# Second projection: the next norm's sum of squares taken from the raw tile times the final weights

## The diff under test

The final weights are multiplied into the raw tile first (`weigh`), into the buffer of the scaled tile. ScalarE's second sum of squares reads that product, and the square of the first reciprocal root, divided by 1024, goes into the second root as its scale. VectorE makes the residual from the product by one scaling, and the next norm's tile by one scaling with the product of both reciprocal roots and the next weights. The loops of ScalarE and VectorE are reordered: both norms of a tile come in one turn of the loop, `weigh` runs ahead by a tile, and the value copies of ScalarE move up by one turn.

```diff
@@ -2348,6 +2348,7 @@
         stats = nc.alloc_sbuf_tensor_at("norm3_stats", [P, 7, TT], F32,
                                         offset=misc + 2 * LONG * 4 + len(WINDOWS) * PAD * 4)
         totals, rms, rstd = ([stats[:, 2 * i + n, :] for n in range(2)] for i in range(3))
+        rstd_square = stats[:, 6, :]
         flat = m.res[:].rearrange("p t d -> p (t d)")
         raw = flat[:, 0:4 * D].rearrange("p (u s h k c) -> p u s h k c", u=2, s=2, h=2, k=H)
         sums = flat[:, 4 * D:6 * D].rearrange("p (n k c) -> p n k c", n=4, k=H)
@@ -2361,7 +2362,9 @@
         squared = [sem(f"{name}_squared") for name in ("final", "norm3")]
         rms_done = [sem(f"{name}_rms_done") for name in ("final", "norm3")]
         rstd_done = [sem(f"{name}_rstd_done") for name in ("final", "norm3")]
+        square_done = sem("final_rstd_square_done")
         normed = sem("final_normed")
+        weighted = sem("final_weighted")
         scaled_done = sem("norm3_scaled_done")
         turned = sem("norm3_turned")
         hT_high_done = sem("norm3_high_done")
@@ -2578,12 +2581,18 @@
             def square(n, t):
 
                 if n:
-                    act.wait_ge(normed, t + 1)
+                    act.wait_ge(weighted, t + 1)
+                    act.wait_ge(squared[0], t + 1)
+                    source = scaled[t % 2][:]
                 else:
                     act.wait_ge(tile_in[t], 16)
-                nc.scalar.activation(squares[:], m.res[:, t, :], ACT.Square, accum_out=totals[n][:, t:t + 1]).then_inc(squared[n], 1)
+                    source = m.res[:, t, :]
+                nc.scalar.activation(squares[:], source, ACT.Square, accum_out=totals[n][:, t:t + 1]).then_inc(squared[n], 1)
                 act.wait_ge(squared[n], t + 1)
-                nc.scalar.activation(rms[n][:, t:t + 1], totals[n][:, t:t + 1], ACT.Sqrt, bias=m.eps[:], scale=1.0 / D) \
+                if n:
+                    act.wait_ge(square_done, t + 1)
+                scale = rstd_square[:, t:t + 1] if n else 1.0 / D
+                nc.scalar.activation(rms[n][:, t:t + 1], totals[n][:, t:t + 1], ACT.Sqrt, bias=m.eps[:], scale=scale) \
                     .then_inc(rms_done[n], 1)
 
             def value_leaves(t):
@@ -2641,20 +2650,18 @@
                     nc.scalar.activation(into(f, 1, 0), bank(f, "P4"), ACT.Copy,
                                          scale=HEAD ** -0.5 if kind == "k" else 1.0).then_inc(corner_out, 1)
 
-            for t in range(TT + 2):
+            for t in range(TT + 1):
                 if t < TT:
-                    if t >= 2:
-                        act.wait_ge(squared[1], t - 1)
+                    if t:
+                        act.wait_ge(squared[1], t)
                     square(0, t)
-                if 1 <= t <= TT:
-                    act.wait_ge(squared[0], min(t + 1, TT))
-                    square(1, t - 1)
-                if t >= 2:
-                    act.wait_ge(turned, t - 1)
-                    nc.scalar.activation(blocks.tile(blocks.high_part, t - 2), turn_ps(t - 2), ACT.Copy).then_inc(hT_high_done, 1)
-                if 4 <= t < TT:
-                    value_leaves(t - 4)
-            for t in range(4, 6):
+                    square(1, t)
+                if t:
+                    act.wait_ge(turned, t)
+                    nc.scalar.activation(blocks.tile(blocks.high_part, t - 1), turn_ps(t - 1), ACT.Copy).then_inc(hT_high_done, 1)
+                if 3 <= t < TT:
+                    value_leaves(t - 3)
+            for t in range(5, 6):
                 value_leaves(t)
             for n in range(AHEAD):
                 high(n)
@@ -2703,18 +2710,32 @@
                 nc.vector.reciprocal(rstd[n][:, t:t + 1], rms[n][:, t:t + 1]).then_inc(rstd_done[n], 1)
                 dve.wait_ge(rstd_done[n], t + 1)
 
-            def final_norm(t):
+            def weigh(t):
+
                 if t == 0:
                     dve.wait_ge(final_in, 16)
-                inverse(0, t)
-                nc.vector.scalar_tensor_tensor(out=m.res[:, t, :], in0=m.res[:, t, :], scalar=rstd[0][:, t:t + 1],
-                                               in1=final_row, op0=ALU.mult, op1=ALU.mult).then_inc(normed, 1)
-
-            def next_norm(t):
-                inverse(1, t)
+                dve.wait_ge(tile_in[t], 16)
                 if t >= 2:
                     dve.wait_ge(turned, t - 1)
-                nc.vector.scalar_tensor_tensor(out=scaled[t % 2][:], in0=m.res[:, t, :], scalar=rstd[1][:, t:t + 1],
+                nc.vector.tensor_tensor(scaled[t % 2][:], m.res[:, t, :], final_row, ALU.mult).then_inc(weighted, 1)
+
+            def final_norm(t):
+                inverse(0, t)
+                nc.vector.scalar_tensor_tensor(out=rstd_square[:, t:t + 1], in0=rstd[0][:, t:t + 1], scalar=1.0 / D,
+                                               in1=rstd[0][:, t:t + 1], op0=ALU.mult, op1=ALU.mult).then_inc(square_done, 1)
+                dve.wait_ge(weighted, t + 1)
+                nc.vector.tensor_scalar(m.res[:, t, :], scaled[t % 2][:], rstd[0][:, t:t + 1], None, ALU.mult) \
+                    .then_inc(normed, 1)
+
+            def next_norm(t):
+                dve.wait_ge(rms_done[1], t + 1)
+                nc.vector.reciprocal(rstd[1][:, t:t + 1], rms[1][:, t:t + 1]).then_inc(rstd_done[1], 1)
+                dve.wait_ge(rstd_done[1], 2 * t + 1)
+                nc.vector.tensor_tensor(rstd[1][:, t:t + 1], rstd[1][:, t:t + 1], rstd[0][:, t:t + 1], ALU.mult) \
+                    .then_inc(rstd_done[1], 1)
+                dve.wait_ge(rstd_done[1], 2 * t + 2)
+                dve.wait_ge(normed, t + 1)
+                nc.vector.scalar_tensor_tensor(out=scaled[t % 2][:], in0=scaled[t % 2][:], scalar=rstd[1][:, t:t + 1],
                                                in1=gamma_row, op0=ALU.mult, op1=ALU.mult).then_inc(scaled_done, 1)
 
             def leave(t):
@@ -2799,16 +2820,19 @@
 
             early_raw = {name: blocks.raw(given) for name, given in (("T1", B.T1), ("T2", B.T2), ("T3", B.T3), ("T4", B.T4))}
             t1, t2, t3, t4 = (early_raw[name] for name in ("T1", "T2", "T3", "T4"))
-            for t in range(TT + 2):
-                if t < TT:
-                    final_norm(t)
-                if 1 <= t <= TT:
-                    next_norm(t - 1)
-                if t >= 2:
-                    leave(t - 2)
-                if t == TT - 1:
+            for t in range(2):
+                weigh(t)
+            for t in range(TT):
+                final_norm(t)
+                next_norm(t)
+                if t:
+                    leave(t - 1)
+                if 2 <= t + 1 < TT and t:
+                    weigh(t + 1)
+                if t == TT - 2:
                     dve.wait_ge(out_done, TT // 2)
                     whole(t1, 0, 0)
+            leave(TT - 1)
             dve.wait_ge(out_done, TT)
             whole(t3, 0, BANK)
             difference(t1, t3, t1, 2)
```

## The program it belongs to

```python
def rmsnorm(x, g):
    xf = x.astype(jnp.float32)
    y = xf * lax.rsqrt(jnp.mean(xf * xf, axis=-1, keepdims=True) + EPS)
    return (y * g.astype(jnp.float32)).astype(x.dtype)

# first_block ends:
    return rmsnorm(x, final_g)

# second_block, l = 0, begins:
    h = rms_norm(x, norm_mix_pre[l])     # the same formula
    proj = h @ w_in[l]
    q, k, v, u, gates = jnp.split(proj, splits, axis=-1)
...
    x = x + rms_norm(mix, norm_mix_post[l])   # x, the final norm's output, is needed again
```

## Where the time went without the edit

| what | value |
|---|---|
| median of three runs | 2434.15 us (2433.5 to 2434.4) |
| the profiled execution, its own time | 2434.05 us |
| its span in the profile | 2432.3 us |
| TensorE busy | 2310.1 us, 95% of the span |
| VectorE busy | 1758.5 us, 72% |
| ScalarE busy | 1141.5 us, 47% |

### Its profile

One profiled execution on the slowest core, in us unless ns is written; L12 is line 12 of the kernel. 1 busy time (PEld: TensorE's weight loads), 2 busy tenths in 40 slices (PEclk: granted clock), 3 DMA queues, 4 the chain that ended last, 5 costly groups with the idle time before them and its releaser, 6 DMA issues. The chain is left out here.

```text
span 2432.3 us, 28695 instructions
## 1 busy us (share of the span) xinstructions
PE 2310.1 (95%) x10892; PEld 1757.0 (72%) x10892; DVE 1758.5 (72%) x1965; ACT 1141.5 (47%) x1413; POOL 400.7 (16%) x276
## 2 busy tenths in 40 slices
PE   7999999959999999996999999999979999998998
PEld 6776566836666666664878886677868888887887
DVE  5552586368999998886874545745589999887877
ACT  4221123227777777676534436712354444433434
POOL 3110100011322223221030001200123323310000
PEclk8999999969999999998999999999989999999999
DMA  5112033369999999996423324052212322217684
GB/s 170 48 46 70 18 122 136 141 237 336 378 371 371 365 366 372 364 346 220 141 96 113 130 78 148 1 176 102 82 49 87 95 79 87 90 49 247 229 294 156
DMA packets 212722, 426.00 MB, mean 175 GB/s; under 512 B 19479, under 2 KB 124951, under 8 KB 196201
## 3 DMA queue, kind: packets, MB, share of 16 engines
q1 hardware_dynamic: 203368, 407.35, 47.1%
q0 software_dynamic: 9216, 16.81, 3.0%
HBM read 373.48 MB, written 59.76 MB: 178 GB/s over the span
## 5 line engine op out<-in xcount | busy, mean ns | idle before, releaser
L143 PE MATMUL up_ps<-blocks_high,up_operand_high 128*128 128x512 f32 x616 | 240.7, 391 | 3.9 <-PEq L3274 3.9
L145 PE MATMUL up_ps<-blocks_high,up_operand_rest 128*128 128x512 f32 x616 | 240.4, 390 | 0.0
L1524 DVE TENSOR_TENSOR expert_rest<-expert_early_raw,expert_high 128x2048 fp32r<-128x2048 f32 x75 | 170.4, 2289 | 22.1 <-ACT expert_high L1518 21.4
L1961 POOL DMA_INDIRECT mixed_residual<-y_rows,row_ids x32 | 112.3, 3510 | 419.9 <-DVE y_rows L1904 419.9
L1518 ACT ACTIVATE expert_high<-expert_early_raw 128x2048 fp32r<-128x2048 f32 x75 | 143.3, 1913 | 25.7 <-DMA expert_early_raw<-in_w_up_dram 9.8
L1524 DVE TENSOR_TENSOR expert_rest<-expert_raw,expert_high 128x2048 fp32r<-128x2048 f32 x60 | 136.3, 2290 | 20.5 <-ACT expert_high L1518 20.2
L1524 DVE TENSOR_TENSOR expert_rest<-res,expert_high 128x2048 fp32r<-128x2048 f32 x57 | 129.8, 2291 | 21.2 <-ACT expert_high L1518 20.9
L3743 DVE TENSOR_TENSOR up_operand_rest<-res,up_operand_high 128x512 fp32r<-128x512 f32 x152 | 141.2, 940 | 3.4 <-ACT up_operand_high L3699 3.4
L2768 DVE TENSOR_TENSOR second_op_rest<-res,second_op_high 128x512 fp32r<-128x512 f32 x98 | 74.3, 762 | 93.5 <-ACT second_op_high L2605 93.5
L144 PE MATMUL up_ps<-plain_blocks_rest,up_operand_high 128*128 128x512 f32 x352 | 137.9, 392 | 0.0
L143 PEld LDWEIGHTS up_ps<-blocks_high,up_operand_high 128*128 128x128 f32 x616 | 116.2, 189 | 28.5 <-DVE up_operand_rest L3398 4.2
(11 more groups left out here) (497 smaller groups left out, 6097.0 us busy)
## 6 DMA issues: line engine op xcount, KB each, us to landing
expert_early_raw<-in_w_gate_dram SPq DMA_DIRECT2D x27, 1024.0 KB, 25.4
expert_early_raw<-in_w_up_dram SPq DMA_DIRECT2D x24, 1024.0 KB, 23.6
expert_early_raw<-in_w_down_dram SPq DMA_DIRECT2D x24, 1024.0 KB, 26.6
expert_raw<-in_w_down_dram SPq DMA_DIRECT2D x22, 1024.0 KB, 24.8
res<-in_w_up_dram SPq DMA_DIRECT2D x88, 256.0 KB, 4.0
expert_raw<-in_w_up_dram SPq DMA_DIRECT2D x21, 1024.0 KB, 23.8
res<-in_w_gate_dram SPq DMA_DIRECT2D x20, 1024.0 KB, 25.8
res<-gated_products SPq DMA_DIRECT2D x77, 256.0 KB, 3.1
```

The lines of the kernel that those rows point to most:

```text
L143: nc.tensor.matmul(out, w_high, x_high, start=start, stop=False, skip_group_check=goes_on)
L145: return nc.tensor.matmul(out, w_rest, x_high, start=False, stop=stop, skip_group_check=goes_on)
L1524: self.nc.vector.tensor_tensor(self.rest_part[:, s, :], self.raw[n % RAW_SLOTS], self.high_part[:, s, :].bitcast(F32), ALU.subtract).then_ ...
L1961: pool.indirect_dma_start(m.mixed_dram, bass.IndirectOffsetOnAxis(ap=ids, axis=0), y[:, s, :], None, bounds_check=SEQ - 1, oob_is_err=Fals ...
```

## Timing with the edit

About level: a run takes 0.47% more time than it did.

The changed kernel takes 2444.8 us (2442.58 to 2447.02, six runs) against 2433.43 us before: ratio 1.0047, 95% interval 1.0037 to 1.0057, about 11.4 us slower (9.0 to 13.9). Its profiled execution took 2444.72 us, with a span of 2442.9 us.

The account below looks back on a forecast made before the run. The prediction took TensorE as the bound where the change acts. TensorE resuming 6.8 us later at the second block's split gave 2440.9 us, between 2438.0 and 2444.5, with slower at 0.78; with only the earlier start left, 2433.4.

Parts of the forecast that it names:

- Taking the final-weight product off the chain: Start of the stage: the 1.28 us product leaves the chain between the two sums of squares; about 0.8 us earlier.
- one chain of 5.8 us a tile: Later tiles: product 1.2, square and root 1.5, two tiny operations 0.4, scaling 1.28, subtraction 1.23; TensorE takes 6.3.
- The 2.28 us block sum: Last tile: the sum also stands in its chain, so its transpose starts at about 1175.7 us instead of 1171.69.
- The copy ahead of the split: End of the tiles: ScalarE copies value tile 4 first, at 1179.5 instead of 1175.58; last subtraction ends 1182.4 instead of 1175.11.
- The sum stopped there: Second block's split: first half done at about 1205 us instead of 1198.2, TensorE resuming 6.8 us later; predicted 2440.9 us.
- A second step: Time moves at two places only: the stage's start and the second block's split, where TensorE waits 1.05 us at 1198.35.

## Review

### Why the direction was right and the size too small

The prediction was 2440.9 us, 6.8 us more than before, and at most 2444.5; the kernel takes 2444.8, 11.4 us more than before. The main cause is an order on ScalarE: the new loop copies out value tile 4 ahead of splitting the last tile into its rounded part and remainder, and the last transpose stands in the middle of that very product. ScalarE idled 6.24 us there, VectorE 5.79 us behind it, and TensorE 3.73 us where it starts on the second block's split, the parts of the second token block that VectorE makes. With that copy alone put back, and all of the new arithmetic kept, the kernel took 2438.77 us (5.6 over the kernel before beside it); with that copy alone moved ahead in the kernel before, and no new arithmetic, it took 2440.51 us (6.8 over). So the copy is about half of the loss. The other part of what the traces show is VectorE's first sum of token blocks, which now stands in the last tile's chain: with all value copies put back, moving that sum behind the last tile's norms brought the split forward by 2.9 us.

The table sets the traces side by side, in us. The first tile's arrival is the start of ScalarE's first square, the end is ScalarE's last copy of a partial product of the projection, and the last column is worked out from the ratio of the times of all runs.

| kernel | TensorE's wait for the last tile | arrival to the split's start | TensorE's wait at the split | split's start to the end | time over the kernel before |
|---|---|---|---|---|---|
| before | none | 68.0 | 1.05 | 263.15 | |
| changed, first trace | 2.27 | 74.6 | 3.73 | 264.55 | 11.4 |
| changed, second trace | 2.27 | 73.2 | 3.73 | 264.7 | 10.9 |
| changed, copy 4 put back | 2.26 | 72.2 | 1.05 | 263.1 | 5.6 |
| changed, all value copies put back by a turn | 1.96 | 71.8 | 1.05 | 263.1 | 4.4 |
| the same, and the block sum behind the last tile's norms | 0.23 | 68.9 | 1.48 | 263.1 | 2.9 |
| before, copy 4 moved ahead | none | 70.35 | 3.73 | 264.8 | 6.8 |

- *Taking the final-weight product off the chain between the two sums of squares would bring the first tile forward by about 0.8 us.* Right: from the first tile's arrival to its transposes it is 1136.52 - 1130.32 = 6.20 us before and 1136.63 - 1131.51 = 5.12 after. It doesn't show at the end, where TensorE waits for VectorE's split of the second block.
- *Weight product, square, root, scaling and subtraction become one chain of 5.8 us a tile, which TensorE nearly hides.* Right, though the five terms as written add up to 5.6: from the second tile to the seventh the scaled tiles follow one another in 5.6 to 6.0 us, and tile 4 (counted from 0) costs one wait of 1.06 us. The residual's scaling has one tensor input and took 0.75 us, the two-input weight product 1.22. The Trainium skill, "VectorE: DVE Perf Modes", section "The perf-mode tier table", gives fp32 scaling by a scalar a faster mode than fp32 products of two tensors; the two rows agree in direction.
- *The 2.28 us block sum lengthens the last tile's chain, and the last transpose comes 4.0 us later.* Mechanism right, size too large: it came 43.9 us after the first tile's arrival instead of 41.4, 2.5 later. With the copies put back, moving the sum behind the last tile's norms cut TensorE's wait for that tile from 1.96 to 0.23 us.
- *The copy ahead of the split lets the last subtraction end about 7.3 us late, and TensorE resumes 6.8 us later.* The order was right; that the size fits the first trace is luck. Counted from the arrival the subtraction ended 7.2 us later there (1183.48 - 1131.51 = 52.0 against 1175.11 - 1130.32 = 44.8), and TensorE resumed 6.6 us later. But two errors cancelled: the last transpose came 1.5 us sooner than forecast, and behind TensorE's wait of 2.27 us for it the granted clock fell (0.72 over 1174 to 1180 us), which the forecast leaves out. The eight transposes took 1.97 us instead of 1.09, and copy 4 came 49.2 us after the arrival. In the second trace, where the clock stayed at 1.00 behind the same wait, copy 4 came at 47.7, the subtraction ended 5.7 us later than before, and TensorE resumed 5.1 us later.
- *The sum stopped there.* This is the step that failed: it took the wait at the second block's split as time lost once, and put the clock behind it at nothing. Behind the wait of 3.73 us the granted clock went to 0.50 and a matmul took 0.63 us instead of 0.39. From that split to the end of the projection it is 263.1 to 263.15 us in the four kernels whose wait was 1.05 or 1.48 us, and 264.55 to 264.8 in the three traces whose wait was 3.73. The drop costs 1.4 to 1.7 us. The Trainium skill, "TensorE: Matmul & The Clock Gate", section "What's actually happening", has the clock set by how busy TensorE has lately been; the granted clock behind the long wait, at half of full speed, agrees.

The clock is only 1.4 to 1.7 of the 4.6 us by which 6.8 falls short of 11.4. A second step did not hold: that time moves at the start of the stage and at that split alone. From the first tile's arrival to the end of the projection the two traces of the changed kernel took 8.0 and 6.7 us more than before; the times of all runs rose by 11.4 and 10.9. The 3.4 and 4.2 us between them lie outside of the stage, and their cause stays open.

The added work of VectorE as such is not the main cause: with all copies put back and the block sum behind the last tile's norms, all of that work was still done, and the second block's split started 68.9 us after the first tile against 68.0 before. That kernel took 2437.63 us, 2.9 over the kernel before beside it (0.7 to 5.1 by the interval), so in time a small rest isn't excluded.

What stays open is what lies outside of the stage. By their spans the two traces are 10.6 and 8.4 us longer than that of the kernel before, so the stage is most of each trace, but not all of the 11.4 of the medians. In every variant the time rose by more than its stage did, by 0.7 to 4.2 us. The first tile's arrival lay between 1130.3 and 1132.7 us in seven traces, though the kernel's code ahead of it is the same, and the one trace of the kernel before has the earliest. The latest is that of the kernel before with copy 4 moved ahead, whose code is the same until some 45 us after the arrival; a ScalarE instruction ahead of the stage (line 1880) that starts at 684.59 us in the kernel before starts at 688.18 there. So executions of the same code differ by more than these arrivals do, and a late arrival needs no change of code. How late the first tile comes in other executions of the kernel before wasn't traced.

### What to carry to other kernels

When a loop is turned around to shorten a dependent chain, follow the last turn on every engine's list: an unrelated copy that moves up by one turn can put a split behind a product that itself waits for the last tile. A wait that the critical engine already has is where lateness arrives nearly in full (6.6 of 7.2 us here), and a long one on TensorE can cost the clock behind it too: 1.4 to 1.7 us behind a wait of 3.73. To tell such an order from the work, put the one instruction back in the new kernel, and move it alone in the old one.

### What the runs showed of the hardware

The clock's answer to a wait of about 2 us is not the same each time. TensorE waited 2.27 us for the last tile in both traces of the changed kernel; once its eight transposes then took 1.97 us, with a granted clock of 0.72 over 1174 to 1180 us, and once 1.09, with 1.00. A wait of 2.26 us with copy 4 put back and one of 1.96 with all value copies put back were followed by transposes of 1.72 and 1.80 us; a wait of 2.07 us, at tile 4 in the kernel with the block sum moved as well, by 1.09 us. The waits of 3.73 us at the second block's split were followed by the lower level in all three traces (0.83 over 1200 to 1210 us, against 1.00 where the wait was 1.05 or 1.48), though in two of them the first three matmuls still took 0.39 to 0.47 us, as behind the wait of 1.05 us before, and 0.63 us came only then.
